# One layer on one core: group norm from a centred V, worked between the attention's units, and probabilities divided on VectorE before they are turned

## Chip, core and metric

The kernel runs on one core of a Trainium2 chip. The metric is the device time of one execution in microseconds (us), as a median of several executions; lower is better.

## What is computed

One transformer layer in fp32 on x of 512 tokens by 1024 features: an adaptive RMS norm, a projection z, two mixers side by side (an RWKV-7 recurrence with 8 heads of 64, and causal attention with 8 heads of 64), gates, an output projection, and a mixture of 32 experts with two per token. What bears on the change is the end of the recurrence and the softmax of the attention:

```python
# y: (tokens, heads, 64), linear in v at every token
mean = jnp.mean(y, axis=-1, keepdims=True)
var = jnp.mean(jnp.square(y - mean), axis=-1, keepdims=True)
yn = ((y - mean) * lax.rsqrt(var + LN_X_EPS)).reshape(B, S, H * N)
yn = yn * lnx_g + lnx_b
bonus = (sum(r * k * r_k) * v).reshape(B, S, H * N)
y_a = (yn + bonus) * g
...
p = softmax(scores); out = p @ v
```

The state of the recurrence, and so y, is a sum of terms each linear in v, so that taking the head's mean off v takes it off y.

## The kernel before

Five engines work in order, each on its own list of instructions, and wait on semaphores: PE (matmuls), DVE, ACT and POOL (elementwise), SP (transfers). Accumulators lie in eight PSUM banks of 512 columns; `banks[i]` is a pair of them. Only ACT and DVE read PSUM.

**Projection and preparation (to about 199 us).** Weights are split in two parts (`three_passes`, L1702) and multiplied on PE. Between the passes, `turn(ct, t)` (L1739 to L1747), called 16 times, transposes four 128x128 pieces per call: V (`zr[:, 8 + ct, :]`), two forms of the keys and the queries of the recurrence, all by PE's transpose against the identity.

**Recurrence (199 to 321 us).** Chunks of 64 tokens are solved in two halves of four groups (`solve_step`, `chain`, `outputs`). The last step, `outputs(half, n)`, leaves y for one chunk in an odd bank; ACT copies it to `ahat` (L762), eight times in all. POOL meanwhile norms and rotates q and k of the attention (L955 to L982) and is done at 307 us.

**Group norm (321.6 to 336 us, then POOL).** PE sums each head's y over its 64 features (L1978, four 128x512 products with `head_ones`), DVE subtracts the mean (L1308) and squares (L1311), PE sums the squares in the same way (L1985), ACT takes the root of four 128x512 tiles (L772), DVE the reciprocals of four tiles (`norm_inverse`, L1313 to L1316; two ahead of the attention, two after its units 1 and 3, `NORM_AT`). Between these PE makes the output gate g (L1982) and ACT copies it (L769). POOL then does six passes per tile (L988 to L993): multiply by the inverse, scale and shift, add the bonus, multiply by the gate, and the two parts that the next product needs. `gn_done` counts the tiles. After the fourth, POOL clears `mod` (L995) and fetches a bias (L996), for which DVE's `ada_piece(0)` (L1365) waits. SP's loads of the router's weights wait on `gn_done` (L453).

**Turning q and k (332 to 337 us).** PE transposes eight 128x512 tiles (L1996); ACT copies all eight to `qT`, `kT` (L776). PE waits for all of them (L1999).

**Attention (337 to 383 us).** 16 units `u`: a pair of heads by a tile of 128 queries, the longest tile first, so units 0, 4, 8 and 12 see 512 keys and units 3, 7, 11 and 15 see 128 (`tile_of`). Steps of a unit:
- `scores(u)` on PE (L2001): mask and q times k, into `banks[u % 2]`, once the exponentials of unit u - 2 have read it
- `row_max(u)` on DVE (L1318, L1321)
- `exps(u)` on ACT (L778, L785): two exponentials into `PROB[u % 2]`, with their sums
- `inverse_sum(u)` on DVE (L1323, L1326), two numbers per query
- `turn_probs(u)` on PE (L2017, L2023), and ACT's copy, `turned_probs` (L794, L799)
- `weighted(u)` on PE (L2026): two small products that spread the inverse sums over the features (L2034), copied by ACT (`sums_out`, L788, L792), and the product with V (L2042) into bank 6
- `y_att(u)` on DVE (L1328, L1333): bank 6 times the spread sums, to `bhat`. The next unit's product with V waits for it.

PE's order is written by hand:
```python
for u in range(NUNIT):
    turn_probs(u)
    if u + 2 < NUNIT:
        scores(u + 2)
    if u:
        weighted(u - 1)
```
After units 4, 6, 8 and 10 (`BR_CUT_AT`), ACT and DVE split a quarter each of the branch weights (`cut_branch_weights`; L812, 1024 columns, then L1342). The high parts go over q and k in `qkv`.

**Merge, output, router (383 to 596 us), experts (596 us to the end).** `project(0)` (L2055) needs `gn_done`, and the quarters of the weights. `cut_item(0)` on ACT and DVE (L801, L1335; the cuts are at L592 and L1085) stands behind the attention in both queues, and the first `gate` (L2067) waits for it. Each expert's weights (6 MB) stream from HBM through three slots that PE's progress frees.

## Time and profile before

| | |
|---|---|
| median of 3 runs | 1059.73 us |
| lowest, highest | 1057.11, 1061.92 us |
| profiled execution, its own time | 1064.75 us |
| its span in the trace | 1062.8 us |
| PE busy | 1018.5 us (96%) |
| DVE, ACT, POOL busy | 531.7, 314.6, 133.3 us |
| HBM read | 272 MB |

The span is what the trace covers; the execution's own time has 2 us around it. Times of day below are us from the span's start. A busy PE is one with a matmul in flight: a single one takes some 0.2 us longer in a row than it keeps the next one waiting, so the cost of a matmul is read from the starts of what follows. A count on PE can be twice that of the source, since an fp32 product of two plain operands shows as two instructions; a transpose shows as one. The number in brackets behind a row is the engine's idle time just before it, and who ended it.

### The profile page before, as it was taken

How to read it: one execution, taken by the hardware profiler on the slowest of the kernel's cores; microseconds unless marked ns; L12 is line 12 of the kernel's file. 1: busy time of each engine (PE TensorE's matmuls, PEld its weight loads, DVE VectorE, ACT ScalarE, POOL GpSimd, SP SyncE). 2: the span in 40 equal slices, each digit the busy share in tenths (PEclk: the TensorE clock that was granted, in tenths of full speed). 3: DMA queues.
4: the chain of work that ended last, by engine and by line, in shares of the span. 5: the costliest groups of instructions: out<-in, count | busy, mean ns of one | idle time of the engine just before them, and what ended most of it. 6: DMA issues, size and time to landing. Idle time of an engine off the chain costs nothing.

```text
span 1062.8 us, 19582 instructions
## 1 busy us (share of the span) xinstructions
PE 1018.5 (96%) x8614; PEld 663.8 (62%) x8614; DVE 531.7 (50%) x789; ACT 314.6 (30%) x546; POOL 133.3 (13%) x156
## 2 busy tenths in 40 slices
PE   8999999999898899999999999999999999999998
PEld 6777899998895678878788433444444443444343
DVE  4668842345545757575765533444334333433344
ACT  4467742033236761321433111111111111111110
POOL 0000000464954800000000100000000000000000
PEclk9999999999999999999999999999999999999999
DMA  9632021000004056566488899999999999999993
GB/s 387 229 117 114 1 80 43 12 5 5 4 4 159 8 178 216 180 218 237 148 364 333 335 405 418 428 428 427 425 428 426 425 429 425 425 430 417 415 416 140
DMA packets 42982, 273.29 MB, mean 257 GB/s; under 512 B 8032, under 2 KB 8176, under 8 KB 28688
## 3 DMA queue, kind: packets, MB, share of 16 engines
q1 hardware_dynamic: 39488, 264.42, 61.8%
q0 software_dynamic: 2400, 4.28, 1.2%
q10 hardware_dynamic: 1008, 3.31, 0.8%
q8 instruction: 69, 1.13, 0.4%
q14 instruction: 17, 0.14, 0.0%
HBM read 272.00 MB, written 4.19 MB: 260 GB/s over the span
## 4 chain that ended last, share of the span: by engine, by line
PE 80%; DMA 9%; DVE 4%; ACT 4%; issue 2%; SPq 0%; DVEq 0%; ACTq 0%; POOLq 0%
PE banks L1705 29%; PE banks L2198 18%; PE banks L2212 9%; DMA w_tok<-in_w 4%; DMA w_qkv<-in_w 3%; PE banks L2236 2%; DMA ring<-in_w_mix 2%; PE banks L1863 2%; PE banks L1865 2%; PE banks L2237 2%; PE banks L2204 2%; PE banks L1878 1%; PE banks L2184 1%; ACT xT L914 1%; DVE tokm_r L1085 1%
## 5 line engine op out<-in xcount | busy, mean ns | idle before, releaser
L1584 DVE TENSOR_TENSOR hid<-banks,silu_a 64x512 f32<-64x512 f32 x32 | 22.2, 693 | 199.1 <-ACT silu_a L919 199.1
L2212 PE MATMUL banks<-w_ring,hidT 128*64 128x512 f32 x512 | 116.8, 598 | 1.1 <-ACT hidT L923 1.1
L1571 DVE SCALAR_TENSOR_TENSOR mod<-banks,row_weight,mod 64x512 f32<-64x512 f32 x64 | 47.9, 748 | 70.4 <-PE banks L2212 69.3
L919 ACT ACTIVATE silu_a<-banks 64x512 f32<-64x512 f32 x32 | 18.9, 591 | 207.7 <-PE banks L2199 207.7
L2198 PE MATMUL banks<-w_tok,xT 128*64 128x512 f32 x176 | 78.3, 596 | 1.9 <-DMA w_ring<-in_w 1.8
L2199 PE MATMUL banks<-w_tok,xT 128*64 128x512 f32 x176 | 79.6, 606 | 0.0
L2199 PE MATMUL banks<-w_ring,xT 128*64 128x512 f32 x176 | 78.3, 596 | 0.0
L1578 DVE TENSOR_TENSOR x<-x,banks 128x1024 f32<-128x1024 f32 x60 | 71.8, 1219 | 12.6 <-PE banks L2237 12.2
L2212 PEld LDWEIGHTS banks<-w_ring,hidT 128*64 128x64 f32 x512 | 34.3, 136 | 67.0 <-issue 65.7
L2198 PE MATMUL banks<-w_ab,xT 128*64 128x512 f32 x160 | 72.4, 606 | 3.2 <-DMA w_tok<-in_w 3.2
L1705 PE MATMUL banks<-x_r,ring_r 128*128 128x512 f32 x192 | 74.9, 390 | 0.6 <-DVE tokm_r L1085 0.6
L2198 PE MATMUL banks<-w_ring,xT 128*64 128x512 f32 x160 | 70.7, 595 | 2.1 <-DMA w_qkv<-in_w 1.9
L1705 PE MATMUL banks<-ring_r,hT_r 128*128 128x256 f32 (+1 forms) x224 | 69.0, 331 | 2.0 <-DVE zr_r L1085 2.0
L2199 PE MATMUL banks<-w_qkv,xT 128*64 128x512 f32 x160 | 70.8, 595 | 0.0
L923 ACT ACTIVATE hidT<-banks 128x256 f32<-128x256 f32 x32 | 12.3, 383 | 168.1 <-PE banks L2204 168.1
L1007 POOL DMA_INDIRECT picked<-h_table,pair_slots x16 | 15.9, 995 | 351.9 <-PE banks L2184 345.4
L1705 PE MATMUL banks<-x_r,tokm_r 128*128 128x512 f32 x152 | 59.7, 393 | 0.0
L2236 PE MATMUL banks<-pairs_r 128*128 128x512 f32 x120 | 51.1, 426 | 5.2 <-ACT xT L914 4.6
L1372 DVE SCALAR_TENSOR_TENSOR mod<-ada_buf,small,mod 128x512 f32<-128x512 f32 x64 | 48.0, 750 | 11.6 <-DMA ada_buf<-in_w_ada 6.7
L758 ACT ACTIVATE ring<-banks 128x512 f32<-128x512 f32 (+1 forms) x64 | 33.1, 517 | 64.9 <-PE banks L1878 30.9
L2198 PEld LDWEIGHTS banks<-w_tok,xT 128*64 128x64 f32 x176 | 23.0, 137 | 45.4 <-issue 44.8
L2198 PEld LDWEIGHTS banks<-w_ab,xT 128*64 128x64 f32 x160 | 21.5, 139 | 44.0 <-issue 43.4
(394 smaller groups left out, 2316.5 us busy)
## 6 DMA issues: line engine op xcount, KB each, us to landing
w_ring<-in_w SPq DMA_DIRECT2D x42, 2048.0 KB, 25.0
w_tok<-in_w SPq DMA_DIRECT2D x16, 2048.0 KB, 25.9
ada_buf<-in_w_ada SPq DMA_DIRECT2D x64, 256.0 KB, 3.2
w_ab<-in_w SPq DMA_DIRECT2D x8, 2048.0 KB, 25.7
w_qkv<-in_w SPq DMA_DIRECT2D x7, 2048.0 KB, 29.2
w_tok<-in_w SPq DMA_DIRECT2D x24, 512.0 KB, 17.2
w_ring<-in_w SPq DMA_DIRECT2D x24, 512.0 KB, 17.4
w_ring<-in_w SPq DMA_DIRECT2D x10, 1024.0 KB, 15.1
```

The costliest lines, as they stand in the source:

```text
L758: act.activation(dst.rearrange("p h n -> p (h n)"), src, ACT.Copy).then_inc(solve_a[k], 1)
L1372: dve.scalar_tensor_tensor(mod[:, n, :], ada_buf[:, q % NADA, :], small[:, 8 + k:9 + k], mod[:, n, :], ALU.mult, ALU.add).then_inc(ada_use ...
L1571: dve.scalar_tensor_tensor(dst[:, 512 * n:512 * n + 512], bank[5][SLOTS * n:SLOTS * n + SLOTS, :], weight_of(e), gate2[:, n, :], ALU.mult, ...
L1578: dve.tensor_tensor(xx, xx, product_banks(q)[:, :, :], ALU.add).then_inc(prod_v, 1)
L1584: dve.tensor_tensor(hid[:, :], bank[3][SLOTS:P, :], silu_a[:, :], ALU.mult).then_inc(hid_v, 1)
L1705: mm = pe.matmul(dst, a[i][:, k, col_a], b[l][:, k, col_b], start=(k == 0 and n == 0), stop=(k == nk - 1 and n == 2))
L1863: mm = pe.matmul(b_[rows, at], tt_, inv, start=True, stop=True)
L1865: mm = pe.matmul(a_[rows, at], invt, pp, start=True, stop=True)
L2198: pe.matmul(bank[2][0:SLOTS, :], rows, w1_of(k), start=(k == 0), stop=(k == KT - 1))
L2199: mm = pe.matmul(bank[3][SLOTS:P, :], rows, w3[:, k, :], start=(k == 0), stop=(k == KT - 1))
L2212: mm = pe.matmul(bank[5][SLOTS * n:SLOTS * n + SLOTS, :], hidT[:, k, :], w2[:, k, 512 * n:512 * n + 512], start=(k == 0), stop=(k == 3))
L2236: pe.matmul(product_banks(q)[:, n, :], onto, rows_hi[:, 512 * n:512 * n + 512], start=True, stop=False)
```

## The change

- The constants get a 128x128 matrix `centre`, the identity less 1/64 within a head. In `turn`, V is no longer transposed but multiplied by it in the same place, so the V of the recurrence is transposed and centred at once. The V of the bonus stays as it was.
- ACT writes the squares of each output chunk (`y_squares`) ahead of its copy; the casts of the mask and the identity move from behind the recurrence to its middle.
- The sums of squares are four products with 32 columns each, packed into the four quarters of one bank. One root (128x512) and two reciprocals (128x256) take the place of four and four. Per tile `spread_inverse` multiplies a row per head out to its 64 features (two products of 64 columns side by side in bank 7), and DVE's `normed` multiplies `ahat`, the gain and that bank. The four are placed after units 1, 2, 8 and 9.
- POOL adds the shift to the V of the bonus beforehand, and then has four passes per tile instead of six.
- The q and k tiles are turned in the order in which the units need them: four ahead of the units, four after units 3 to 6. Of the gate's four products two stand ahead of the units, the others after units 0 and 7. These, and the spreads, share bank 7.
- Probabilities have three buffers instead of two. DVE divides them (`normalised`, in place, after its own reciprocal, which it waits for) one unit ahead of their transposition; `turn_probs` waits for that. The products that spread the inverse sums, and ACT's copy of them, go, and `y_att` is a copy.
- PE's order is scores(u + 2), turn_probs(u), weighted(u - 1); ACT runs the exponentials two units ahead. ACT calls one small exponential ahead of the first unit.
- The branch weights are split after units 10 to 13.

```diff
+    parts["centre"] = eye - same / HD
...
+        gn_rows, gn_inverse = mod[:, 0, :], mod[:, 1, :]
...
-        PROB = [flat[:, 4096 + 1024 * b:5120 + 1024 * b].rearrange("p (o n) -> p o n", o=2) for b in range(2)]
+        PROB = [flat[:, at:at + 1024].rearrange("p (o n) -> p o n", o=2) for at in (4096, 5120, 0)]
...
+        y_squares = ada_buf[:, 1:5, :]
...
-        NORM_AT = (1, 3)
+        QK_ORDER = (0, 4, 1, 5, 2, 6, 3, 7)
+        QK_BANK = (4, 6, 5, 7, 7, 7, 7, 7)
+        QK_AT = {3: 4, 4: 5, 5: 6, 6: 7}
+        GATE_BANK = (4, 5, 7, 7)
+        GATE_AT = {0: 2, 7: 3}
+        SPREAD_GN_AT = {1: 0, 2: 1, 8: 2, 9: 3}
+        GN_MM = {"squares": 1, "gate0": 2, "gate1": 3, "gate2": 4, "spread0": 5, "spread1": 6, "gate3": 7, "spread2": 8, "spread3": 9}
...
-        BR_CUT_AT = (4, 6, 8, 10)
+        BR_CUT_AT = (10, 11, 12, 13)
...
+    if half == 0:
+        act.activation(ident_bf, ident, ACT.Copy)
+        act.activation(mask_bf, const("diag_mask"), ACT.Copy)
     for n in range(4):
         at = 4 * half + n
         act.wait_ge(out_y, at + 1)
+        act.activation(y_squares[:, :, CH * at:CH * at + CH], bank[2 * n + 1][:, 0:256].rearrange("p (c t) -> p c t", c=CT), ACT.Square)
         act.activation(ahat[:, :, CH * at:CH * at + CH], bank[2 * n + 1][:, 0:256].rearrange("p (c t) -> p c t", c=CT), ACT.Copy).then_inc(out_a, 1)
...
-act.wait_ge(rope_done, 2 * TT)
-act.activation(ident_bf, ident, ACT.Copy)
-act.activation(mask_bf, const("diag_mask"), ACT.Copy)
-for ct in range(CT):
-    act.wait_ge(gn_mm, 2 * CT if ct == CT - 1 else CT + ct + 1)
-    act.activation(xs[4 + ct], bank[4 + ct][:, :], ACT.Copy).then_inc(gn_a, 1)
-for ct in range(CT):
-    act.wait_ge(gn_mm, 2 * CT + ct + 1)
-    act.activation(xs[ct], bank[ct][:, :], ACT.Sqrt, bias=eps_x, scale=1.0 / HD).then_inc(gn_a, 1)
-
-for j in range(8):
-    act.wait_ge(qk_mm, j + 1)
-    act.activation((qT, kT)[j // 4][:, j % 4, :], bank[4 + j % 4][:, :], ACT.Copy, scale=(1.0 if j // 4 else -HD ** -0.5)).then_inc(qk_a, 1)
+def turned_qk(i):
+    j = QK_ORDER[i]
+    act.wait_ge(qk_mm, i + 1)
+    act.activation((qT, kT)[j // 4][:, j % 4, :], bank[QK_BANK[i]][:, :], ACT.Copy, scale=(1.0 if j // 4 else -HD ** -0.5)).then_inc(qk_a, 1)
+
+def gate_out(ct):
+    act.wait_ge(gn_mm, GN_MM[f"gate{ct}"])
+    act.activation(xs[4 + ct], bank[GATE_BANK[ct]][:, :], ACT.Copy).then_inc(gn_a, 1)
+
+for i in range(3):
+    turned_qk(i)
+act.wait_ge(gn_mm, GN_MM["squares"])
+act.activation(gn_rows, bank[3][:, :], ACT.Sqrt, bias=eps_x, scale=1.0 / HD).then_inc(gn_a, 1)
+turned_qk(3)
+act.activation(small[:, 57:58], one, ACT.Exp)
 
 def exps(u):
 
     i, at = tile_of(u), 8 * (u % 4)
-    if u >= 2:
-        act.wait_ge(pt_mm, u - 1)
+    if u >= 3:
+        act.wait_ge(pt_mm, u - 2)
     act.wait_ge(max_v, u + 1)
     for odd in range(2):
-        act.activation(PROB[u % 2][:, odd, 0:P * (i + 1)], banks[u % 2][:, odd, 0:P * (i + 1)], ACT.Exp, bias=stat[:, at + odd:at + odd + 1],
+        act.activation(PROB[u % 3][:, odd, 0:P * (i + 1)], banks[u % 2][:, odd, 0:P * (i + 1)], ACT.Exp, bias=stat[:, at + odd:at + odd + 1],
...
-def sums_out(u):
-    act.wait_ge(rs_mm, u + 1)
-    if u >= 2:
-        act.wait_ge(pv_out, u - 1)
-    act.activation(rsum[:, u % 2, :], bank[7][:, 0:P], ACT.Copy).then_inc(rs_out, 1)
...
 exps(0)
+gate_out(0)
+gate_out(1)
+exps(1)
 for u in range(NUNIT):
-    if u + 1 < NUNIT:
-        exps(u + 1)
+    if u + 2 < NUNIT:
+        exps(u + 2)
     turned_probs(u)
-    if u:
-        sums_out(u - 1)
+    if u in GATE_AT:
+        gate_out(GATE_AT[u])
+    if u in QK_AT:
+        turned_qk(QK_AT[u])
     if u in BR_CUT_AT:
         cut_branch_weights(0, BR_CUT_AT.index(u))
-sums_out(NUNIT - 1)
 cut_item(0)
...
 for ct in range(CT):
-    y_, c1 = ahat[:, ct, :], slice(ct, ct + 1)
-    pool.wait_ge(gn_v, 2 * CT + ct + 1)
-    seq(pool.tensor_tensor(y_, y_, xs[ct], ALU.mult))
-    seq(pool.tensor_scalar(y_, y_, col["lnx_g"][:, c1], col["lnx_b"][:, c1], ALU.mult, ALU.add))
+    seq(pool.tensor_scalar(zr[:, 8 + ct, :], zr[:, 8 + ct, :], col["lnx_b"][:, ct:ct + 1], None, ALU.add))
+
+for ct in range(CT):
+    y_ = ahat[:, ct, :]
+    pool.wait_ge(gn_v, 2 + ct + 1)
+    pool.wait_ge(gn_a, 1 + ct + 1)
     seq(pool.tensor_tensor(y_, y_, zr[:, 8 + ct, :], ALU.add))
     seq(pool.tensor_tensor(y_, y_, xs[4 + ct], ALU.mult))
...
-dve.wait_ge(out_a, NCH)
-for ct in range(CT):
-    dve.wait_ge(gn_mm, ct + 1)
-    y_ = ahat[:, ct, :]
-    dve.scalar_tensor_tensor(y_, bank[ct][:, :], -1.0 / HD, y_, ALU.mult, ALU.add).then_inc(gn_v, 1)
-for ct in range(CT):
-    dve.wait_ge(gn_v, ct + 1)
-    dve.tensor_tensor(xs[ct], ahat[:, ct, :], ahat[:, ct, :], ALU.mult).then_inc(gn_v, 1)
-
-def norm_inverse(ct):
-
-    dve.wait_ge(gn_a, CT + ct + 1)
-    dve.reciprocal(xs[ct], xs[ct]).then_inc(gn_v, 1)
+def norm_inverse(half):
+    c = slice(256 * half, 256 * half + 256)
+    dve.wait_ge(gn_a, 1)
+    dve.reciprocal(gn_inverse[:, c], gn_rows[:, c]).then_inc(gn_v, 1)
+
+def normed(ct):
+    dve.wait_ge(gn_mm, GN_MM[f"spread{ct}"])
+    dve.scalar_tensor_tensor(ahat[:, ct, :], ahat[:, ct, :], col["lnx_g"][:, ct:ct + 1], bank[7][:, :], ALU.mult, ALU.mult).then_inc(gn_v, 1)
...
-def inverse_sum(u):
-    at = 8 * (u % 4)
+def normalised(u):
+    at, n = 8 * (u % 4), P * (tile_of(u) + 1)
     dve.wait_ge(exp_a, 2 * u + 2)
-    dve.reciprocal(stat[:, at + 6:at + 8], stat[:, at + 4:at + 6]).then_inc(rsum_v, 1)
+    seq(dve.reciprocal(stat[:, at + 6:at + 8], stat[:, at + 4:at + 6]))
+    for odd in range(2):
+        prob = PROB[u % 3][:, odd, 0:n]
+        dve.tensor_scalar(prob, prob, stat[:, at + 6 + odd:at + 7 + odd], None, ALU.mult).then_inc(rsum_v, 1)
...
-    dve.wait_ge(rs_out, u + 1)
-    dve.tensor_tensor(bhat[:, p, P * i:P * i + P], bank[6][:, 0:P], rsum[:, u % 2, :], ALU.mult).then_inc(pv_out, 1)
+    dve.tensor_copy(bhat[:, p, P * i:P * i + P], bank[6][:, 0:P]).then_inc(pv_out, 1)
...
+row_max(0)
 norm_inverse(0)
+row_max(1)
+normalised(0)
 norm_inverse(1)
-row_max(0)
-row_max(1)
 for u in range(NUNIT):
-    inverse_sum(u)
     if u + 2 < NUNIT:
         row_max(u + 2)
-    if u in NORM_AT:
-        norm_inverse(2 + NORM_AT.index(u))
+    if u + 1 < NUNIT:
+        normalised(u + 1)
     if u - 1 in BR_CUT_AT:
         cut_branch_weights(0, BR_CUT_AT.index(u - 1))
     if u:
         y_att(u - 1)
+    if u in SPREAD_GN_AT:
+        normed(SPREAD_GN_AT[u])
 y_att(NUNIT - 1)
...
-    for i, src in enumerate((zr[:, 8 + ct, :], xp[1], xp[4], ahat[:, ct, :])):
+    pe.matmul(bank[7][:, 0:P], zr[:, 8 + ct, P * t:P * t + P], const("centre"), start=True, stop=True)
+    for i, src in ((1, xp[1]), (2, xp[4]), (3, ahat[:, ct, :])):
...
+def turn_qk(i):
+    j = QK_ORDER[i]
+    c0 = W * (j // 4) + P * (j % 4)
+    for t in range(TT):
+        if i < 2:
+            pe.wait_ge(rope_done, 2 * t + 1 + j // 4)
+        mm = pe.transpose(bank[QK_BANK[i]][:, P * t:P * t + P], qkv[:, t, c0:c0 + P], ident)
+    mm.then_inc(qk_mm, 1)
+
+def output_gate(ct):
+    pe.matmul(bank[GATE_BANK[ct]][:, :], lora_g[:, P * ct:P * ct + P], zr[:, 13, :], start=True, stop=True).then_inc(gn_mm, 1)
+
+def spread_inverse(ct):
+    rows = slice(HD * (ct // 2), HD * (ct // 2) + HD)
+    for h in range(2):
+        c = 32 * ct + 16 * h
+        mm = pe.matmul(bank[7][HD * h:HD * h + HD, :], ident[rows, c:c + 1].to_broadcast([HD, HD]), gn_inverse[rows, :], start=True, stop=True)
+    mm.then_inc(gn_mm, 1)
+
+turn_qk(0)
+turn_qk(1)
+pe.wait_ge(out_a, NCH - 1)
+turn_qk(2)
 pe.wait_ge(out_a, NCH)
 for ct in range(CT):
-    pe.matmul(bank[ct][:, :], const("head_ones"), ahat[:, ct, :], start=True, stop=True).then_inc(gn_mm, 1)
-
-pe.wait_ge(s_lora_w, 48)
-for ct in range(CT):
-    pe.matmul(bank[4 + ct][:, :], lora_g[:, P * ct:P * ct + P], zr[:, 13, :], start=True, stop=True).then_inc(gn_mm, 1)
-for ct in range(CT):
-    pe.wait_ge(gn_v, CT + ct + 1)
-    pe.matmul(bank[ct][:, :], const("head_ones"), xs[ct], start=True, stop=True).then_inc(gn_mm, 1)
-
-for j in range(8):
-    if j >= 4:
-        pe.wait_ge(qk_a, j - 3)
-    else:
-        pe.wait_ge(gn_a, j + 1)
-    for t in range(TT):
-        if j in (0, 4):
-            pe.wait_ge(rope_done, 2 * t + 1 + j // 4)
-        c0 = W * (j // 4) + P * (j % 4)
-        mm = pe.transpose(bank[4 + j % 4][:, P * t:P * t + P], qkv[:, t, c0:c0 + P], ident)
-    mm.then_inc(qk_mm, 1)
-pe.wait_ge(gn_a, 2 * CT)
-pe.wait_ge(qk_a, 8)
+    mm = pe.matmul(bank[3][32 * ct:32 * ct + 32, :], const("head_ones")[:, 48:80], y_squares[:, ct, :], start=True, stop=True)
+mm.then_inc(gn_mm, 1)
+turn_qk(3)
...
+    pe.wait_ge(qk_a, 2 * (p + 1))
...
-    pe.wait_ge(exp_a, 2 * u + 2)
+    pe.wait_ge(rsum_v, 2 * u + 2)
...
-            mm = pe.transpose(banks[2][:, odd, P * kt:P * kt + P], PROB[u % 2][:, odd, P * kt:P * kt + P], ident)
+            mm = pe.transpose(banks[2][:, odd, P * kt:P * kt + P], PROB[u % 3][:, odd, P * kt:P * kt + P], ident)
...
-    pe.wait_ge(rsum_v, u + 1)
-    if u:
-        pe.wait_ge(rs_out, u)
-    for odd in range(2):
-        at = 8 * (u % 4) + 6 + odd
-        mm = pe.matmul(bank[7][HD * odd:HD * odd + HD, 0:P], stat[:, at:at + 1].to_broadcast([P, HD]), ident, start=True, stop=True)
-    mm.then_inc(rs_mm, 1)
...
 scores(0)
+pe.wait_ge(gn_a, 1)
 scores(1)
+pe.wait_ge(s_lora_w, 48)
+output_gate(0)
+pe.wait_ge(qk_a, 3)
+output_gate(1)
+pe.wait_ge(gn_a, 3)
 for u in range(NUNIT):
-    turn_probs(u)
     if u + 2 < NUNIT:
         scores(u + 2)
+    turn_probs(u)
     if u:
         weighted(u - 1)
+    if u == 0:
+        pe.wait_ge(qk_a, 4)
+        output_gate(2)
+    elif u == 1:
+        pe.wait_ge(gn_a, 4)
+        pe.wait_ge(gn_v, 2)
+        spread_inverse(0)
+    elif u == 2:
+        pe.wait_ge(gn_v, 3)
+        spread_inverse(1)
+    elif u == 3:
+        pe.wait_ge(gn_v, 4)
+        turn_qk(4)
+    elif u == 4:
+        pe.wait_ge(qk_a, 5)
+        turn_qk(5)
+    elif u == 5:
+        pe.wait_ge(qk_a, 6)
+        turn_qk(6)
+    elif u == 6:
+        pe.wait_ge(qk_a, 7)
+        turn_qk(7)
+    elif u == 7:
+        pe.wait_ge(qk_a, 8)
+        output_gate(3)
+    elif u == 8:
+        pe.wait_ge(gn_a, 5)
+        spread_inverse(2)
+    elif u == 9:
+        pe.wait_ge(gn_v, 5)
+        spread_inverse(3)
```

## Rows read from the trace of the kernel before

**Rows 1.** The page: shares of the chain that ended last, by engine.
```profile
PE 80%; DMA 9%; DVE 4%; ACT 4%; issue 2%; SPq 0%; DVEq 0%; ACTq 0%; POOLq 0%
```

**Rows 2.** Windows: stretch, length, busy us (instructions) per engine, granted clock, DMA share, GB/s.
```profile
88.00:172.00 84.00, 84.00 (x562) 73.82 (x561) 52.31 (x60) 49.58 (x68) 0.00 (x0) 1.00 0.18 63
...
341.07:382.75 41.68, 38.28 (x428) 29.14 (x428) 27.00 (x51) 33.03 (x97) 27.64 (x21) 1.00 0.04 6
596.00:1062.00 466.00, 448.01 (x2058) 185.21 (x2056) 179.80 (x238) 67.06 (x127) 13.84 (x14) 1.00 0.97 405
```

**Rows 3.** Timeline from the last output to the first transposed probabilities: start, us, instruction [idle before].
```profile
321.57 3.70 PE L1978 MATMUL banks<-ahat,consts 128*128 128x512 f32 x8 [0.48 <-ACT ahat L762]
...
331.98 3.66 PE L1996 MATMUL banks<-consts,qkv 128*128 128x128 f32 x32
...
336.92 0.27 PE L2009 MATMUL banks<-zr 128*128 128x128 bf16 x2 [1.29 <-ACT tokm L776]
...
338.31 2.09 DVE L1321 TENSOR_REDUCE zr<-banks 128x2 f32<-128x1024 f32 x2 [1.42 <-PE banks L2014]
...
341.07 1.09 PE L2023 MATMUL banks<-consts,ring 128*128 128x128 f32 x8 [1.73 <-ACT ring L785]
```

**Rows 4.** Timeline of PE at the start: 32-column tiles, and full 128x128 fp32 products.
```profile
13.65 1.92 PE L1659 MATMUL banks<-ring,small 128*32 128x512 f32 x16 [0.57 <-DMA ring<-in_w_ada]
...
21.58 2.92 PE L1671 MATMUL banks<-consts 128*128 128x128 f32 x24
```

**Rows 5.** Instructions by form (xcount, busy us, mean ns, idle before).
```profile
L1321 DVE TENSOR_REDUCE zr<-banks 128x2 f32<-128x1024 f32 x4 | 4.9, 1218 | 3.5 <-PE banks L2014 3.5
L1316 DVE RECIPROCAL mod<-mod 128x512 f32<-128x512 f32 x4 | 13.2, 3333 | 1.9 <-ACT mod L772 1.9
...
L785 ACT ACTIVATE ring<-banks,zr 128x512 f32<-128x512 f32 x8 | 5.4, 682 | 2.9 <-DVE zr L1321 2.9
...
L1587 DVE TENSOR_SCALAR pairs_r<-consts 128x512 fp32r<-128x512 f32 x3 | 1.4, 477 | 0.0
...
L1311 DVE TENSOR_TENSOR mod<-ahat 128x512 f32<-128x512 f32 x4 | 2.5, 683 | 0.0
```

**Rows 6.** Timeline of PE in one unit late in the attention.
```profile
370.67 0.44 PE L2034 MATMUL banks<-consts,zr 128*64 128x128 f32 x4
370.94 0.82 PE L2042 MATMUL banks<-ring,qkv 128*64 128x128 f32 x12
```

**Rows 7.** Waits of PE in the attention: us in total, times, longest.
```profile
PE banks L2042 <- DVE bhat L1333: 2.2, 2, 1.6
...
PE banks L2023 <- ACT ring L799: 1.1, 4, 0.4
```

**Rows 8.** Timeline of DVE and PE at the attention's end.
```profile
370.78 1.22 DVE L1321 TENSOR_REDUCE zr<-banks 128x2 f32<-128x1024 f32 x1 [1.37 <-PE banks L2014]
...
389.07 0.50 PE L1705 MATMUL banks<-x_r,ring_r 128*128 128x512 f32 x1 [0.58 <-DVE tokm_r L1085]
```

**Rows 9.** Timeline of DVE and POOL where both work on tensors in SBUF.
```profile
203.45 0.42 DVE L1225 TENSOR_TENSOR ring<-ring,consts 128x256 f32<-128x256 f32 x1
...
271.47 4.96 DVE L1272 TENSOR_TENSOR ring<-ring,consts 128x256 f32<-128x256 f32 x4
...
357.70 1.69 DVE L1342 TENSOR_TENSOR ring_r<-ring,mid_r 128x1024 fp32r<-128x1024 f32 x1
...
358.41 1.62 POOL L989 TENSOR_SCALAR ahat<-ahat,cols 128x512 f32<-128x512 f32 x1
...
362.83 1.48 POOL L992 TENSOR_SCALAR zr_r<-ahat 128x512 fp32r<-128x512 f32 x1
363.60 1.22 DVE L1342 TENSOR_TENSOR ring_r<-ring,mid_r 128x1024 fp32r<-128x1024 f32 x1
```

**Rows 10.** Windows: PE where the granted clock fell (columns as in rows 2).
```profile
274.00:278.00 4.00, 1.78 (x47) 1.67 (x45) 3.75 (x6) 0.00 (x0) 3.77 (x5) 0.89 0.00 0
278.00:280.00 2.00, 2.00 (x44) 2.00 (x42) 0.00 (x0) 0.60 (x1) 1.92 (x2) 0.50 0.04 8
```

More of the change, by code:

```diff
@@ L281, in hybrid_layer @@
         s_mm, max_v, exp_a = sem("s_mm"), sem("max_v"), sem("exp_a")
-        gn_done, rsum_v, rs_mm, rs_out = (sem(n) for n in ("gn_done", "rsum_v", "rs_mm", "rs_out"))
+        gn_done, rsum_v = sem("gn_done"), sem("rsum_v")
         cut_a, cut_v = sem("cut_a"), sem("cut_v")
```

## Prediction

> **What bounds the kernel now.** I read the chain of waits first: PE holds 80% of it [rows 1]. So a microsecond is won where PE stops waiting or does less, and a faster DVE counts only where PE waits for it. The windows then give PE's share stage by stage [rows 2]. In the passes with the turns PE has no idle time at all (84.00 of 84). In the attention it works 38.28 of 41.68 us, with DVE at 27.00 and POOL at 27.64: not full, but close enough that work moved to DVE can turn the bound. In the expert stage the DMA share is .97 and PE is at 448 of 466; the weights' slots are freed by PE's progress, so both ends of that stage shift with the attention's end, and I carry what is won before it one to one.
>
> The third view is the timeline between recurrence and attention [rows 3]. The last output lies with ACT at 321.1, and the first turn of probabilities begins at 341.07. In these 20 us the chain passes through sums, squares, roots, eight turned tiles, ACT's eight copies, one table load, scores, maxima and exponentials. That stretch is what the change goes for.
>
> All terms are made against the profiled execution, 1064.75 us (span 1062.8, some 2 us around it). The median of the runs is 1059.73, 5.0 lower; I put the sum of the terms on the median.
>
> **Term 1, V centred where it was transposed: +1.8.** A transpose costs .114 (32 in 3.66 [rows 3]). A plain fp32 product of the same size costs .23 (12 in 2.92, less the .16 by which a row outlasts its work [rows 4]). Sixteen times .11 is 1.8, on an engine without a gap [rows 2], so all of it counts. Bounds 1.6 and 2.0.
>
> **Term 2, the way to the first turned probabilities: -10.7.** The new chain, from 321.1:
> - PE: three turned tiles at .46 (4 transposes each), the squares, one more tile. The squares are four products of 32 columns in four quarters; eight such products took 1.92 [rows 4], so 1.0 for four. Sum 2.8: 323.9. ACT's squares and copies of the last chunk run beside the first three tiles.
> - scores(0) 1.3 (336.92 to the maxima's start, less its wait), to 325.35; row_max(0) 1.22 [rows 5], to 326.55.
> - DVE then does half a root's reciprocal, 1.75 (half of 3.33 [rows 5], and .08 of start), to 328.3, then row_max(1), .95, to 329.25. ACT's exponentials of unit 0 (two at .68 with their sums) end at 328.0, beside that.
> - Own reciprocal .2 and two divides of 512 columns at .48: 330.4. The divide has no row in the trace. I take 477 ns, the TENSOR_SCALAR of 512 columns [rows 5], as the nearest in form; half of the two-input product's 683 is the lower end and 683 itself the upper one, which give 330.1 and 330.8.
>
> 341.07 to 330.4 is 10.7. The table load and the root are taken ahead by ACT, where it is idle. If they are not, 1.3 comes back. Bounds -11.8 and -9.5.
>
> **Term 3, the loop, nobody in anybody's way: +4.2.** Into the loop come four spreads (two products of 64 columns over 512, side by side: .86 to .9), two gate products (.86), four turned tiles (.46): +7.2. Out go the products that spread the sums, .27 per unit [rows 6], ten of them in the first ten units: -2.7. The loop's waits of PE for ACT's turned copies and DVE's bank 6, 3.3 in all [rows 7], mostly go, as the sum copy goes from ACT and y_att gets shorter. That leaves +1.2 to row_max(12); I take 1.4. From there DVE decides: four cuts now stand there (1.22 each [rows 9], 4.8), five units of divides (128, 512, 384, 256 and 128 columns, each twice; 2816 columns at .93 ns are 2.6, with .5 of starts and five reciprocals at .2, so 4.15), four maxima (3.3), seven copies (1.5): 13.8, and 1.0 for the last turn, copy and product. That is 14.8, against 12.0 before (370.78 to 382.75 [rows 2, 8]): +2.8. Ends for the term: +1.5 if the cuts fall in DVE's gaps, +6.
>
> **Term 4, DVE's divides beside POOL's passes: +6.** POOL now works on ahat just while DVE divides in SBUF. What the trace shows of two engines in SBUF [rows 9]: a DVE product of 256 columns takes .42 alone, and four of them 4.96 beside POOL, so 1.24 each, three times as long. A cut went from 1.22 to 1.69 beside POOL's L989, which took 1.62 where its others took .77; another beside L992 was not slowed (1.22). But these are operations with two inputs, the divide has one. POOL has some 21 us of passes, in two blocks of about 10.6 (four passes for each of two tiles), with seven units, that is 14 divides, beside them. If each loses .8 (1.24 less .42), that is 11.2; DVE has some 3 us of slack in these units, which leaves 8.2. As half of POOL's passes have a single input and one such did not disturb, I take 6. Ends: 0, and 12.7 (rival C).
>
> **Term 5: -0.6.** The first gate waited .58 for cut_item(0) [rows 8]. ACT now comes to it earlier, as it has no sum copies.
>
> **Costed at nothing, with its cover.** ACT's squares of the chunks (.38 each) lie in the solve phase, where it is idle ahead of its copies; POOL's shift of V and its last pass end near 373, some 10 us before the merge needs them; the clearing of mod, the bias and DVE's ada_piece(0) behind it follow 6 us after the attention; SP's router loads wait for `gn_done` as before and have 150 us; the constants grow by 64 KB at the start. ACT loses sixteen copies of .28 in the loop and gains four turned tiles and two gates (.5 each). PE now waits on `gn_v` before each spread: behind it stand the next scores, and these feed row_max. I count no wait, since `normed` stands right behind y_att on DVE, a unit ahead.
>
> **Sum.** +1.8 -10.7 +4.2 +6 -0.6 = +0.7, so 1060.4.
>
> **Rivals.** The bound of "the same" is 0.5%, 5.3 us either way, about what a measurement of this kernel can tell.
> - **A, the forecast (.43):** 1060.4, own range 1056.5 to 1065 (terms 3 and 4 between halves of their ends). For it: the threefold time beside POOL [rows 9].
> - **B, the divides do not meet POOL (.32):** one input each, and POOL's single-input L992 left a cut alone [rows 9]. Term 4 is then 0 and the sum -5.3: 1054.4, own range 1049 to 1057.
> - **C, the slower side (.15):** every divide waits until POOL's pass of the moment is over. Place: PE waits for DVE's divides in units 1 to 6 and 8 to 12. Price: nine pairs, 18 divides, each .94 (1.24 less .3 alone, over the four widths) is 17, of which the slack takes a quarter: 12.7 in place of 6. Sum +7.4: 1067, own range 1064 to 1071. It decides from 5.3 us of waiting on: at that point the gain of terms 2 and 5 is used up, and above 10.6 us the kernel is slower by more than 0.5%. Against it: the cut that passed L992 unharmed. The Trainium skill has a rule for this, in SBUF — State Buffer, section "Who interferes with whom": DVE in a two-port mode, which a plain `tensor_scalar` can enter, and GpSimd shut each other out for the whole instruction, and whoever issues first holds the port. For two-input operations the trace agrees (1.24 against .42); no row shows a one-input divide beside POOL. By that rule this case is the forecast, and 1067 its time.
> - **D, PE falls to half its clock (.05):** from 325.4 to 330.3 PE has only scores(1) and two gate products. At 278 to 280 the granted clock was .50, 1.2 of 2.4 GHz, after PE had been busy for 1.78 of the 4 us before [rows 10]. Each microsecond spent at that level loses half a microsecond of work; 5 to 10 us at it cost 2.5 to 5: some 1064. Against it: here PE's share is higher, some 6 us of the 9.3 after the last output, and its pauses are cut into pieces.
> - **E, the edit does not do what it says (.05):** if products in quarters or halves run one after the other, the squares cost 3.6 and not 1.0, and each spread .86 more: +6.0, 1066.4.
>
> **Chances.** Faster by over 0.5% (below 1054.4): half of B (.16), A below its own range (.07), some of D and E (.02): .25. Slower by over 0.5% (above 1065.0): most of C (.12), A above its range (.05), D and E (.05): .22. Between: .53. The range 1051.5 to 1068 leaves out a fifth of B (.06), a third of C (.05), and tails of A, D and E (.07).
>
> **What would show it.** The stage of the turns is longer by 1.8, with PE still full, so that all later marks come 1.8 later (term 1). The first row of L2023's turns comes 9.2 us after the last output is out, and so at 332.2 (term 2; over 2 us later is wrong). Spreads and gates take .86 and the packed squares 1.0 rather than 3.6 (rival E). The divides of 512 columns take about .48 all over the attention in B, up to 1.2 beside POOL in A, and over 1.2 nearly throughout in C. PE waits for the divides ahead of its turns for some 8 us in A, under 3 in B and 14 in C, the tail left out. From row_max(12) to the last copy it is 14.8 (term 3). The attention ends at 384.0 in A (332.2, 45.9 and 6), 378.1 in B and 390.8 in C. The first gate comes without a wait (term 5). The granted clock stays at 1.00 from 322 on (else D).
>
> I am wrong if DVE and POOL do not touch at all, if PE's waits for `gn_v` or for bank 7 hold up the scores behind them, if `cut_item(0)` becomes late, or if an earlier end of the attention only makes PE wait for the experts' weights, so that the gain does not carry.

## The result, and the profile after

Ten runs of the changed kernel have a median of 1063.88 us (1062.54 to 1067.79); the ratio to the kernel before is 1.0037, 95% interval 1.0022 to 1.0053, so 3.9 us slower (2.3 to 5.6). The forecast was +0.7, with a range of 1051.5 to 1068 for the time. The profiled execution took 1063.38 us (span 1061.4), which is 1.4 less than the profiled one of before. That is no contradiction: from the attention's end to the last instruction, where nothing was changed, the spans differ by execution (680.0 before, 676.4 here, 677 to 679 in the experiments in which nothing behind the attention waits longer). So stages are compared below, and totals by ratios.

The timeline from the last output to the first turns, which answers to [rows 3] (the chain by which term 2 was worked out):

```profile
321.69 0.39 ACT L774 ACTIVATE ada_buf<-banks 128x256 f32<-128x256 f32 x1 [0.58 <-PE banks L1938]
...
323.04 1.06 PE L2016 MATMUL banks<-ada_buf,consts 128*32 128x512 f32 x8
...
325.92 1.23 DVE L1331 TENSOR_REDUCE zr<-banks 128x2 f32<-128x1024 f32 x1 [6.07 <-PE banks L2034]
...
327.17 1.75 DVE L1322 RECIPROCAL mod<-mod 128x256 f32<-128x256 f32 x1
...
329.84 0.88 DVE L1339 TENSOR_SCALAR ring<-ring,zr 128x512 f32<-128x512 f32 x2
...
330.64 1.74 DVE L1322 RECIPROCAL mod<-mod 128x256 f32<-128x256 f32 x1
...
330.77 1.09 PE L2043 MATMUL banks<-consts,ring 128*128 128x128 f32 x8 [0.19 <-DVE ring L1339]
...
332.30 0.63 DVE L1331 TENSOR_REDUCE zr<-banks 128x2 f32<-128x512 f32 x1
...
333.88 1.02 ACT L808 ACTIVATE ring<-banks 128x1024 f32<-128x1024 f32 x1
...
335.04 0.85 PE L2043 MATMUL banks<-consts,ring 128*128 128x128 f32 x6 [1.77 <-ACT ring L808]
```

The last output reaches ACT at 321.69, and the first turn begins 9.1 us later; before it was 341.07 less 321.13 (the row of ACT's last copy), 19.9. That saves 10.9. The packed squares take 1.06, the maximum 1.23, the half reciprocal 1.75, the pair of divides .88: term 2 came out step by step (for scores(0) the prediction says 1.3 and adds 1.45; it took 1.40). But the last four rows show a wait that I had not foreseen: the second reciprocal (330.64) holds up the maximum of unit 2 (332.30), ACT takes that unit's exponentials ahead of its copy of unit 0's turned probabilities (333.88), and PE stands still for 1.77.

The attention took 54.3 us from there to the merge's first product (330.77 to 385.04), against 41.7 before. PE's waits from 325 us on, each with its total, its count and the longest, to be set beside [rows 7]:

```profile
PE banks L2043 <- DVE ring L1339: 5.0, 3, 3.6
PE banks L2043 <- ACT ring L808: 4.1, 5, 1.8
...
PE banks L2055 <- DVE bhat L1345: 1.2, 3, 0.5
PE banks L2029 <- ACT mod L784: 0.8, 1, 0.8
```

And the timeline of the longest wait, with the marks after it (compare [rows 8]):

```profile
372.61 0.28 DVE L1345 COPY bhat<-banks 128x128 f32<-128x128 f32 x1
...
373.59 4.10 DVE L1339 TENSOR_SCALAR ring<-ring,zr 128x384 f32<-128x384 f32 x2
...
373.87 3.61 POOL L1010 MEMSET mod<- 128x4096 f32 x1
...
377.74 0.92 PE L2043 MATMUL banks<-consts,ring 128*128 128x128 f32 x6 [3.64 <-DVE ring L1339]
...
379.16 1.98 PE L2055 MATMUL banks<-ring,qkv 128*64 128x128 f32 x16 [0.50 <-DVE bhat L1345]
...
385.04 0.50 PE L1719 MATMUL banks<-zr_r,mid_r 128*128 128x512 f32 x1
...
390.61 0.39 PE L1719 MATMUL banks<-x_r,ring_r 128*128 128x512 f32 x1
```

POOL's clearing of mod takes 3.61, and the two divides that meet it take 4.10 in place of .75: the second stood still until the clearing was over. In the kernel before, DVE's small reciprocals (.15, as elsewhere) and a two-input cut lay beside the clearing, and it held none of them:

```profile
366.01 3.52 POOL L995 MEMSET mod<- 128x4096 f32 x1
...
367.85 1.21 DVE L1342 TENSOR_TENSOR ring_r<-ring,mid_r 128x1024 fp32r<-128x1024 f32 x1
```

Back in the changed kernel, PE then does 16 small products in 1.98 where it took 1.09 in the other long units. The windows say why (columns as in [rows 2]):

```profile
374.00:378.00 4.00, 0.36 (x4) 0.26 (x3) 4.00 (x3) 2.46 (x6) 3.71 (x2) 1.00 0.37 39
378.00:382.00 4.00, 3.50 (x26) 2.70 (x24) 3.93 (x12) 2.45 (x6) 0.35 (x1) 0.57 0.04 6
```

After 4 us with .36 of work, PE's granted clock is .57 on average over the next 4, near the lower of its levels, 1.2 of 2.4 GHz; at that mean at most 1.7 us of work are lost there (an estimate: 4 times .43). The last row of the timeline, the gate, has no wait any more (term 5).

The divides by form, of the changed kernel (xcount, busy, mean ns, idle before):

```profile
L1339 DVE TENSOR_SCALAR ring<-ring,zr 128x384 f32<-128x384 f32 x8 | 6.7, 883 | 0.1
L1339 DVE TENSOR_SCALAR ring<-ring,zr 128x512 f32<-128x512 f32 x8 | 5.3, 710 | 0.1
L1339 DVE TENSOR_SCALAR ring<-ring,zr 128x256 f32<-128x256 f32 x8 | 4.9, 654 | 0.1
L1339 DVE TENSOR_SCALAR ring<-ring,zr 128x128 f32<-128x128 f32 x8 | 3.7, 507 | 0.1
```

### The profile page after: what moved, and what is told of

It reads as the page before. It is cut to its first block, busy times and chain, and to the rows that moved or that the text cites. A ratio compares the mean times of both kernels' runs of the same rounds, so it can differ in the third digit from the quotient of the medians.

```text
span 1061.4 us, 19483 instructions
## 1 busy us (share of the span) xinstructions
PE 1017.6 (96%) x8574; PEld 660.8 (62%) x8574; DVE 537.5 (51%) x815; ACT 311.9 (29%) x536; POOL 131.4 (12%) x152
## 4 chain that ended last, share of the span: by engine, by line
PE 81%; DMA 9%; DVE 6%; ACT 2%; issue 1%; SPq 0%; DVEq 0%; POOLq 0%; ACTq 0%
PE banks L1719 29%; PE banks L2248 18%; PE banks L2262 9%; DMA w_tok<-in_w 4%; DMA w_qkv<-in_w 4%; PE banks L2286 2%; PE banks L1878 2%; PE banks L2287 2%; PE banks L1880 2%; PE banks L2254 2%; DMA tokm<-in_w_ada 2%; PE banks L1893 1%; PE banks L2234 1%; ACT xT L927 1%; DVE ring L1339 1%
## 5 line engine op out<-in xcount | busy, mean ns | idle before, releaser
L1592 DVE TENSOR_TENSOR x<-x,banks 128x1024 f32<-128x1024 f32 x60 | 71.8, 1219 | 12.7 <-PE banks L2287 12.3
```

The lines of the kernel that those rows point to most:

```text
L1592: dve.tensor_tensor(xx, xx, product_banks(q)[:, :, :], ALU.add).then_inc(prod_v, 1)
```

## The experiments

All but the last start from the changed kernel. e4 and e11 hold back POOL's passes, for which the merge then waits, so of them only the turns are read. The ratio is to the kernel before, with its interval. "Turns" is the time from the first row of the first turn of probabilities to that of the last (39.6 before, 52.1 in the changed kernel), and is free of what the other stages do.

| run | median us | ratio | turns, us |
|---|---|---|---|
| changed kernel | 1063.88 | 1.0037 (1.0022 to 1.0053) | 52.1 |
| e1 clearing later | 1060.77 | 1.0008 (0.9991 to 1.0025) | 49.7 |
| e2 V not centred | 1064.02 | 1.0022 (1.0002 to 1.0043) | 54.9 |
| e3 sums spread | 1075.85 | 1.0138 (1.0116 to 1.0161) | 64.0 |
| e4 all of POOL after | 1087.24 (one run) | | 49.7 |
| e5 = e1, reciprocals behind row_max(2) | 1058.07 | 0.9986 (0.9972 to 1.0000) | 47.5 |
| e6 = e1, cuts early | 1063.12 | 1.0031 (1.0019 to 1.0044) | 52.6 |
| e7 = e1, copy first | 1055.93 | 0.9962 (0.9949 to 0.9975) | 46.1 |
| e9 = e5 and e6 | 1059.81 | 0.9995 (0.9981 to 1.0009) | 49.7 |
| e10 = e5 and e7 | 1055.68 | 0.9962 (0.9943 to 0.9980) | 46.2 |
| e11 = e10, all of POOL after | 1081.19 (one run) | | 43.9 |
| e12 = e10, y_att first | 1056.21 | 0.9954 (0.9934 to 0.9974) | 46.0 |
| e13 = before, copy first | 1065.07 | 1.0037 (1.0015 to 1.0058) | 45.9 |

**e1, the clearing moved.**

```diff
             pool.wait_ge(gn_done, CT)
+            pool.wait_ge(rsum_v, 2 * NUNIT)
             seq(pool.memset(mod[:, :, :], 0.0))
```

> Edit: POOL clears mod only after the last divide (one more wait), all else as in the changed kernel. Theory 1 (a one-input divide and any POOL instruction shut each other out; the 3.61 us clearing is the dearest of them): the divides of unit 13, 4.10 us in the changed kernel, go back to .75; PE's wait of 3.64 before unit 13's turns falls to under .5, the granted clock stays at 1.00 in 371 to 390, the last copy of the attention ends near 381 instead of 385.4; total 4 us lower than the changed kernel (3.3 of waiting and .9 of PE at half clock), about 1059.9. Rival (the divide was late for another reason, the table of exponentials or the cut ahead of it): the 4.10 stays and the total is within 1 us. Second rival: the late bias makes DVE's first ada_piece late and PE waits in the merge for it: the attention ends at 381 and the total is within 1 us.

The pair of divides took .77: the clearing was the cause of the 4.10. The total fell by .0029, 3.1 us, so the late bias did not use up the gain. But the turns fell by 2.4, not 4: another wait stood behind it. The timeline of e1:

```profile
373.94 1.51 PE L2044 MATMUL banks<-consts,ring 128*128 128x128 f32 x6 [1.55 <-ACT ring L808]
...
375.38 1.98 PE L2056 MATMUL banks<-ring,qkv 128*64 128x128 f32 x16
```

Unit 13 now waits 1.55 for ACT's copy, and the clock falls there all the same (.58 over 374 to 378). In e1 this copy is PE's dearest wait, 5.6 us in six.

**e2, V not centred.**

```diff
-                pe.matmul(bank[7][:, 0:P], zr[:, 8 + ct, P * t:P * t + P], const("centre"), start=True, stop=True)
-                for i, src in ((1, xp[1]), (2, xp[4]), (3, ahat[:, ct, :])):
+                for i, src in ((0, zr[:, 8 + ct, :]), (1, xp[1]), (2, xp[4]), (3, ahat[:, ct, :])):
```

> Edit: V is transposed as before, not multiplied by centre (this leaves out the centring, so the group norm is of an uncentred y). Theory (16 full products in place of transposes on an engine without a gap): every mark from the recurrence on 1.8 us earlier, total 1.8 lower than the changed kernel, about 1062.1. Rival (the recurrence after it waits for DVE and POOL and absorbs some of it; the last output in the changed kernel was only .5 later than before): the last output at most .5 earlier, total 0 to .7 lower.

The run leaves out the centring, so it is read for its time only. From the first turn of V to the first product of the recurrence it is 110.7 us before and in e2, and 112.2 to 112.3 in the changed kernel, e1, e3 and e4: centring costs 1.5 to 1.6. The expected mark at the last output can't be used: the recurrence takes 119.5 to 122.4 from execution to execution. The ratio (.0015 lower, 1.6 us) agrees, but the intervals overlap. Its turns were longer (54.9), which the edit does not explain; the clock does: it was at .50 in 334 to 338 and .67 in 338 to 342, behind the wait in unit 1, where the changed kernel's profiled execution kept 1.00. e4 shows the same.

**e3, no divides, the sums spread as before.** The products go to bank 7, which the gates, q and k and the group norm use in the loop, so each waits for the other's reader:

```diff
+                pe.wait_ge(rsum_v, u + 1)
+                if u:
+                    pe.wait_ge(rs_out, u)
+                for odd in range(2):
+                    at = 8 * (u % 4) + 6 + odd
+                    mm = pe.matmul(bank[7][HD * odd:HD * odd + HD, 0:P], stat[:, at:at + 1].to_broadcast([P, HD]), ident, start=True, stop=True)
+                mm.then_inc(rs_mm, 1)
...
                 if u:
                     weighted(u - 1)
+                    pe.wait_ge(rs_out, u)
```

> Edit: the new group norm and order stay, but probabilities are not divided: the inverse sums are spread by PE's products, copied by ACT and multiplied in y_att, as before the change (mod cleared after the attention). Theory 1 (the divides beside POOL and in the tail made DVE the limit): DVE loses about 15 us of work in the attention, PE's waits for DVE (5.0 and 1.2) go, the sixteen pairs of small products cost 4.3 and ACT's copies 4.5; first turned probabilities 1.1 earlier (no divide ahead of it); attention ends near 380, total 3 to 5 lower than the changed kernel, 1059 to 1061. Rival (PE is the limit in the loop and the divides only fill DVE's gaps): the 4.3 come on top, total 0 to 3 higher.

Both theories fell: by the ratios it is 10.7 us slower than the changed kernel, and 13.8 slower than e1, where the clearing stands as late as in this run. PE waits for ACT's copy of the sums, which sits behind exponentials and turned probabilities:

```profile
PE banks L2037 <- ACT mod L807: 4.3, 3, 1.9
PE banks L2005 <- ACT mod L807: 4.3, 4, 1.9
PE banks L2015 <- ACT mod L807: 3.5, 3, 1.9
...
PE banks L2009 <- ACT mod L807: 1.4, 1, 1.4
```

That is 13.5 us. Behind such waits the clock fell as well, to .65 over 382 to 386. What the run shows is how the parts of the change hang together: by dividing ahead, the sums need no bank, and bank 7 is free for the rest. It doesn't show what the old way would cost with a bank of its own, as all eight are in use.

**e4, all of POOL after the attention.**

```diff
+            pool.wait_ge(rsum_v, 2 * NUNIT)
             for ct in range(CT):
                 y_ = ahat[:, ct, :]
                 pool.wait_ge(gn_v, 2 + ct + 1)
```

> Edit: all of POOL's passes and the clearing wait for the last divide, so nothing of POOL lies beside the attention (the merge then waits for POOL, so only the attention is read from this run, not the total). Theory 1: all divides take what they take alone (.48, .62, .75, .88 per pair), 9.8 us of DVE time less than in the changed kernel; from the first turned probabilities to the last copy 54.6 us falls to 46 to 48 (of the 9.8, the clearing's 3.3 fully, of the passes' 6.5 about half). Rival (DVE has slack for the passes): only the clearing counts, 50 to 51.

The divides take what they take alone, 10.9 us in place of 20.6:

```profile
L1340 DVE TENSOR_SCALAR ring<-ring,zr 128x512 f32<-128x512 f32 x8 | 3.5, 484 | 0.1
L1340 DVE TENSOR_SCALAR ring<-ring,zr 128x384 f32<-128x384 f32 x8 | 3.0, 418 | 0.1
L1340 DVE TENSOR_SCALAR ring<-ring,zr 128x256 f32<-128x256 f32 x8 | 2.5, 351 | 0.1
L1340 DVE TENSOR_SCALAR ring<-ring,zr 128x128 f32<-128x128 f32 x8 | 1.9, 284 | 0.1
```

The turns took 49.7, as in e1, and I first read that as "the passes cost nothing". The starts of the single units correct it: e4 lost 2.8 between the turns of units 1 and 2 (6.9 against 4.1), and from unit 2 on it was 2.8 shorter than e1 (38.5 against 41.3). The windows of e4 show why:

```profile
330.00:334.00 4.00, 2.22 (x18) 1.46 (x18) 2.56 (x9) 3.23 (x11) 0.00 (x0) 0.95 0.85 365
334.00:338.00 4.00, 4.00 (x24) 1.86 (x22) 0.75 (x2) 0.59 (x1) 0.00 (x0) 0.50 0.02 4
```

After 2.22 of 4 us with work, the clock is .50. e1 had the same 2.22 there and stayed at 1.00, so one and the same wait brings the clock down in one execution and not in another. Part of the 2.8 from unit 2 on is e1's own stretch at a lower clock in its tail. The comparison of e10 with e11 is free of both.

**e5 and e7, the two orders.**

```diff
-            norm_inverse(1)
             for u in range(NUNIT):
                 if u + 2 < NUNIT:
                     row_max(u + 2)
+                if u == 0:
+                    norm_inverse(1)
```

> Edit: on top of the late clearing, DVE's second half of the reciprocals (1.74 us) stands behind row_max(2), not ahead of it. Theory 2 (the loop's missing time is a chain: ACT takes exps(u + 2) ahead of its copy of the turned probabilities of u, so anything ahead of row_max(u + 2) on DVE holds up PE): row_max(2) comes 1.7 earlier, PE's wait of 1.8 for ACT's copy in unit 1 falls to under .4, from the first to the last turn of probabilities 49.8 us becomes 48.3, total 1.5 lower than with the late clearing alone. Rival (another wait takes its place, as the divide of unit 1 is now late): 49.8 stays, total within .5.

```diff
+                turned_probs(u)
                 if u + 2 < NUNIT:
                     exps(u + 2)
-                turned_probs(u)
```

> Edit: on top of the late clearing, ACT copies the turned probabilities of unit u ahead of the exponentials of unit u + 2. Theory 2: PE's waits for that copy (5.6 in 6) fall under 1.5; the exponentials come up to 1 us later, which the divides' lead of one unit covers in part; first to last turn 47 to 48.5; total 1 to 2.5 lower. Rival (the exponentials become the late link: ACT then waits for PE's turns and row_max's result lies idle): PE waits for DVE's divides instead, total 0 to 4 higher.

e5 gave .0022, 2.3 us, which is at the edge of the two intervals; the second unit starts 3.1 after the first instead of 4.3. That is 1.2 of the 2.2 by which the turns fell. The other 1.0 lies between units 13 and 14 (2.35 in place of 3.35), where e1's clock had fallen and e5's stayed at 1.00. e7 gave .0046, 4.9 us, and is faster than the kernel before by .0038 (4.0 us). Its waits:

```profile
PE banks L2044 <- DVE ring L1340: 3.4, 6, 1.2
PE banks L2056 <- DVE bhat L1346: 2.8, 5, 0.7
PE banks L2030 <- ACT mod L784: 0.8, 1, 0.8
```

ACT is gone from the list but for the gate's copy, the clock is at 1.00 throughout, and what is left is DVE, as the rival had it, but for less than was won. It gained more than expected; the stretch at the lower clock went with the waits.

**e6 and e9, cuts early.**

```diff
-        BR_CUT_AT = (10, 11, 12, 13)
+        BR_CUT_AT = (7, 8, 9, 11)
```

> Edit: on top of the late clearing, the branch weights are split after units 7, 8, 9 and 11, not 10 to 13. Theory 2: the four cuts of 1.2 us stood ahead of row_max(13) to row_max(15) and of the last divides and so ahead of ACT's exponentials and copies; spread out they fall in DVE's gaps. PE's wait of 1.55 and the stretch at half clock at 374 to 377 go (the 16 products of V take 1.09 again, not 1.98); first to last turn 49.8 becomes 46.5 to 48; total 2 to 3 lower. Rival (the cuts now meet POOL's passes, and with two inputs they lock each other too): the cuts take up to 2.5 us each and the total is within 1 us.

> Edit: late clearing, reciprocals behind row_max(2), and cuts after units 7, 8, 9 and 11 together. Theory 2: the gains of the two single edits add up, as they lie in different units: attention from first to last turn 45 to 46.5, total 4 lower than with the late clearing alone, about 1057, and lower than the kernel before by 3. Rival: PE's work in the loop (spreads, gates, turned tiles) is the limit once one of them is made, and the total is that of the better single edit.

Wrong in both: 2.4 us slower than e1, and e9 1.0 slower than e5 (a ratio .0009 higher, within the intervals). The cuts themselves kept their 1.21. But they stand with the spreads of the group norm, with the divides beside POOL (2.40 for a pair that takes .62) and ahead of row_max, and PE ran dry at 370 to 374. The windows of e6:

```profile
370.00:374.00 4.00, 1.59 (x12) 1.08 (x12) 3.96 (x7) 1.73 (x6) 3.83 (x4) 0.78 0.02 4
374.00:378.00 4.00, 4.00 (x24) 2.92 (x22) 3.66 (x8) 3.75 (x11) 2.70 (x2) 0.50 0.01 0
```

DVE is at 3.96 of 4; then the clock is at .50. The 3.0 by which e6's turns are longer than e1's are not all the cuts': 1.6 lie between units 1 and 2, where e6's clock was at .59 and e1's at 1.00. e9 and e5 run alike to unit 10, and from there e9 is 2.2 longer. So the late place of the cuts was the better one, by some 2 us of the turns.

**e10, e11, e12.** e10 joins e5 and e7. e11 is e10 with e4's edit. e12 is e10 with y_att(u - 1) ahead of the cut.

> Edit: late clearing, ACT's copy ahead of the exponentials, and the reciprocals behind row_max(2). Theory 2 (PE waited for ACT because ACT waited for row_max): with the copy ahead, PE no longer waits for ACT at all, so the reciprocals' place (worth 2.3 us on top of the late clearing) should be worth little now, 0 to 1 us; total 1055 to 1056. Rival (the two are independent, since the reciprocals also hold up the divide of unit 1): the 2.3 come again, total about 1053.6.

> Edit: as the kernel with late clearing, copy first and reciprocals behind row_max(2), but all of POOL's passes wait for the last divide (the merge then waits for them: only the attention is read). In the order of the changed kernel the passes cost PE nothing (49.8 us from first to last turn with and without them). Theory (they were covered by ACT's chain, and with that gone PE waits for the divides, 3.4 in 6 times): first to last turn falls by 1.5 to 3 us against the same kernel with the passes beside it. Rival (DVE's waits come from the cuts, not from the passes): under .5.

```diff
+                if u:
+                    y_att(u - 1)
                 if u - 1 in BR_CUT_AT:
                     cut_branch_weights(0, BR_CUT_AT.index(u - 1))
-                if u:
-                    y_att(u - 1)
```

> Edit: as the kernel with late clearing, copy first and reciprocals behind row_max(2), and DVE's y_att(u - 1) stands ahead of the cut of 1.2 us. Theory: PE's waits for bank 6 (2.8 us in 5 with copy first, each .5 to .7 in the tail) fall to about 1, total 1 to 1.5 lower. Rival (y_att then waits for PE's product and delays the cut and the next row_max by as much): within .5.

e10 equals e7: the reciprocals' place is worth nothing once ACT copies first, so e5 and e7 take away the same wait, as theory 2 has it. e11's turns took 43.9 against e10's 46.2, both with the clock at 1.00 up to their last turns: POOL's passes cost 2.3. PE's wait for the divides fell from 3.4 to 1.3. In e12 the wait for bank 6 went from 2.7 to .6 and the one for the divides rose from 3.4 to 4.9; the turns were .1 shorter and the ratio .0008 lower, less than its interval: the gain that was expected is not there, and the rival holds.

**e13, the kernel before with ACT's copy first.**

```diff
+                turned_probs(u)
                 if u + 1 < NUNIT:
                     exps(u + 1)
-                turned_probs(u)
```

> Edit: the kernel before the change, with ACT's copy of the turned probabilities of unit u ahead of the exponentials of unit u + 1, all else as before. Question: is the 4.9 us that this order gave in the changed kernel a gain that the change made possible, or one that was to be had without it? Theory 2 (the order pays because the changed kernel's exponentials run two units ahead, so their lateness is covered): here they run one unit ahead, PE's next turn of probabilities waits for them each time, and it is slower, by .5 to 1.5 us a unit in the long units, 5 to 12 in all. Rival (the copy first is better in either): PE's 1.1 of waits for the copy goes, total 1 lower than before.

Slower than the kernel before by 3.9 (1.6 to 6.1), where 5 to 12 were expected. PE waits for the exponentials 4.8 in five; 1.7 of this is ahead of the first turn, as before, and the other 3.1 are new, while the 1.1 for the copy went. With bank 6 (1.5 in place of 2.2) the waits within the loop grew by only 1.3. The turns grew by 6.3, and most of that is the clock: it was at .57 over 338 to 346 and at .79 over 354 to 362, and at 1.00 in the kernel before. So the order does not pay where the exponentials run one unit ahead, and the rival falls. How much of the loss is the waits and how much the clock differs by execution and stays open.

## Why the prediction was right, and where it was not

The time lay in the range, in the upper part of case A's own. By terms:

- **Term 1** (+1.8): 1.5 to 1.6 by the marks (e2).
- **Term 2** (-10.7): -10.9 (9.1 us in place of 19.9). PE's wait of .8 for the gate's copy, to 329.65, was not in it and cost nothing: the first turn behind it still had to wait .19 for the divides.
- **Terms 3 and 4** (+4.2 and +6, 10.2): the attention grew by 12.6, the turns by 12.5. By the experiments 2.4 of it was the clearing (e1), 2.3 the passes (e10 against e11), 3.5 the chain through ACT (e1 against e10, 49.7 and 46.2), of which about 1 was the clock behind it, and 4.4 is left, which is e11 against the kernel before (43.9 and 39.6). The differences were not taken from one kernel and need not add up, so the split is an estimate, good to about 1. The left part is close to PE's added work: a spread costs 1.0 from start to start (336.84 to 337.85), a gate .96, a turned tile .49, so 7.9 in all, less 4.3 for sixteen pairs of small products: 3.6.
- **Term 5** (-0.6): as forecast.

The measured terms add up to some +2.7, which lies within the interval of the +3.9.

So term 3's own sum was good, 4.4 for 4.2 once nobody is in anybody's way. The step that failed in it is the sentence on the waits: "The loop's waits of PE ... mostly go". I reckoned each wait as belonging to the edit next to it (the sum copy) and did not follow ACT's list: exps(u + 2) stands ahead of turned_probs(u), and exps(u + 2) waits for row_max(u + 2), behind whatever DVE has ahead of it. These waits rose from 1.1 to 4.1. In term 4 the kind was right and the sizes were off in opposite directions: the passes cost 2.3 and not 6. Seven pairs of divides lay beside them, as reckoned, but lost 6.4 us (9.7 less the clearing's 3.3) and not 11.2, and PE had slack for 4.1 of that and not 3. And the clearing, which I had "at nothing", 6 us after the attention, came into it, because POOL was done at 373.8, 11 us before the attention's end. The prediction's own figures say so: the last pass near 373, the attention's end at 384. What had covered the clearing before was that DVE did no large one-input work in SBUF beside it, and the change took just that away. The chain (3.5, put at nothing) and term 4 (4.7 in place of 6) partly cancel, so it is in part luck that +0.7 came as near to +3.9 as it did.

The signs were mixed too. Case A wanted some 8 us of waiting for the divides outside the tail, and there were 1.4, which is case B's sign (under 3). From row_max(12) to the merge it was 18.8 (366.21 to 385.04) in place of 14.8, with the clearing in it; in e10 it was 15.4.

Rival C's mechanism is what the divides do: the pair that met the clearing waited for all of it, and pairs beside passes took 1.1 to 2.4 in place of .5 to .9. By the Trainium skill, SBUF — State Buffer, section "Who interferes with whom", that is the exclusive lock of a DVE instruction in a two-port mode. No row names the mode, but the trace agrees (4.10 against .75 beside a 3.61 us clearing), and also in that a two-input cut beside the clearing took 1.21 before the change and 1.22 in e10, as alone. Its price was below the 12.7 because DVE time is not PE time: 9.7 us of DVE's were lost in the changed kernel (20.6 less 10.9), and some 4.7 of PE's (the 2.4 and 2.3 above). Rival D was too low at .05 and in the wrong place: nothing fell at 325 to 330, but the clock fell behind the long waits in the loop, in some executions behind unit 1's already. The changed kernel's ten executions fit that, though only the first has a trace: spans of 1060.6 to 1062.5 at a mean clock of .992 to .996, and 1063.9, 1064.3 and 1065.9 at .991, .990 and .990. Case B fell with e4's forms. Rival E fell with 1.06 for the squares.

The best version (e10, with e7 and e12 alike) beats the kernel before by 4.0 us (2.1 to 6.0 by e10's interval).

## What to carry to other kernels

When work moves to another engine, write down that engine's whole list in order and ask of each entry what it waits for: the costs here were an exponential ahead of a copy (3.5 us) and a clearing that nobody waited for (2.4). The diff moves neither: that order and that clearing stood in the kernel before. A cheap instruction may become dear by its form: look for everything that the other engine does in SBUF in the same stretch, fills included. After a wait of several microseconds look at the granted clock before the wait is priced.

## What the runs showed of the hardware

- A one-input fp32 multiply in SBUF by a number per partition took 284 ns for 128 columns and 484 for 512, .52 ns a column, and was held up beside each kind of POOL's passes and beside the clearing, which only writes (3.74 us for one of 384 columns). The two-input form took 1.21 to 1.22 us for 1024 columns beside the clearing, unharmed, but 2.31 beside a POOL addition of two inputs (e4).
- In the profiled executions of the changed kernel, e1 to e4, e6, e9 and e13 the granted clock fell within the attention, to .50 at the lowest; the stretches of 4 us just before had .36 to 2.5 us of work on PE in most cases. In those of the kernel before, e5, e7, e10 and e12 it stayed at 1.00, though two of them had such stretches too (2.27 before, 2.13 in e7). What decides it between executions stays open: e1 and e4 had the same 2.22 us of work in 330 to 334.
- Two executions of the same recurrence differed by 2.8 us (122.4 before, 119.6 in e13). A stage between two marks tells an effect of 1.5 us that the whole time hides.
